# First products by row halves: q rows 0-3, k rows 0-3, q rows 4-7, k rows 4-7

### What is the reference?

```python
qkv = x @ a_w_qkv[0]                 # (256 x 1024) @ (1024 x 3072)
q, k, v = split(qkv)                 # 16 heads of 64
q, k = partial_rotary(q), partial_rotary(k)
x = LN(alpha * x + softmax(mask(q k^T / 8)) v @ a_w_o[0])
x = LN(alpha * x + (gelu(causal_conv3(x @ w_up)) * (x @ w_gate)) @ w_out)
```

### Which lines change?

The products of layer 0 take turns: q with row blocks 0 to 3, k with 0 to 3, q with 4 to 7, k with 4 to 7, and chunks are numbered and loaded in that order (`chunk_at`). The banks of x for row blocks 0 to 3 are transposed, and split, in pieces of two blocks (256 columns); the last two banks stay whole. `X_TURNS` says ahead of which product (column group, kt, st) a piece is transposed, `X_SPLITS` ahead of which chunk and piece ScalarE and VectorE split it. Warm-up matmuls go from 6, 2, 2 to 4, 5, 0. The loads of the second half of x are issued after chunk 1.

```diff
@@ -34,8 +34,10 @@
 CHUNK = 2048
 FIRST = 3
 PIECES = 4
-WARM_UP = (6, 2, 2)
-X_ORDER = (0, 2, 1, 3)
+WARM_UP = (4, 5, 0)
+X_TURNS = {(0, 0, 1): (2,), (0, 1, 0): (3,), (1, 2, 1): (4,), (1, 3, 1): (5,)}
+X_SPLITS = {(0, 0): (0,), (0, 1): (1,), (0, 2): (2,), (0, 3): (3,), (2, 0): (4, 5)}
+X_PIECES = ((0, 0, 2), (1, 0, 2), (0, 2, 2), (1, 2, 2), (0, 4, 4), (1, 4, 4))
 BATCH, STAGES = 4, 2
 COLUMNS = ((0, 0), (1, 0), (0, 1), (1, 1), (2, 0), (2, 1))
 MASKED = -1e30
@@ -112,6 +114,11 @@
     return COLUMNS.index((mat, g))
 
 
+def chunk_at(layer, cg, half):
+
+    return 2 * half + cg if layer == 0 and cg < 2 else 2 * cg + half
+
+
 def rank(cg):
 
     return sum(mat < 2 for mat, _ in COLUMNS[:cg])
@@ -131,14 +138,16 @@
     def add(step, *needs):
         after[step] = [n for n in needs if n in after]
 
-    chunk = lambda cg, kt: first_chunk + 2 * cg + kt // 4
+    chunk = lambda cg, kt: first_chunk + chunk_at(layer, cg, kt // 4)
 
     ahead = [] if A else [("proj", 1, kt, 0) for kt in range(4)]
     if A:
-        products = [("proj", 0, kt, st) for kt in range(8) for st in range(2)]
+        products = [("proj", 0, kt, st) for kt in range(4) for st in range(2)]
     else:
         products = [("proj", 0, kt, 0) for kt in range(8)] + ahead + [("proj", 0, kt, 1) for kt in range(8)]
     products += [("proj", 1, kt, st) for kt in range(4) for st in range(2) if ("proj", 1, kt, st) not in ahead]
+    if A:
+        products += [("proj", 0, kt, st) for kt in range(4, 8) for st in range(2)]
     products += [("proj", 1, kt, st) for kt in range(4, 8) for st in range(2)]
     products += [("proj", cg, 4 * h + k, st) for cg in range(2, 6) for h in range(2) for st in range(2) for k in range(4)]
 
@@ -372,9 +381,14 @@
 
         return [c for c in COLUMNS if c[0] < 2][n % 4], layer + n // 4
 
-    def x_position(n, f):
-
-        return X_ORDER.index(f) if n == 0 else f
+    def x_count(n, f):
+
+        return len(X_PIECES) + 4 * (n - 1) + f + 1
+
+    def x_part(piece):
+
+        st, k, many = X_PIECES[piece]
+        return side[2 * st + k // 4][:, k % 4 * P:(k % 4 + many) * P], slice(k, k + many), slice(st * P, (st + 1) * P)
 
     def pairs_of(n):
 
@@ -576,31 +590,32 @@
 
             for layer in range(LAYERS):
                 base = layer * LAYER_CHUNKS
-                for cg, (mat, g) in enumerate(COLUMNS):
+                for cg, h in sorted(((cg, h) for cg in range(6) for h in range(2)), key=lambda at: chunk_at(layer, *at)):
+                    mat, g = COLUMNS[cg]
                     if layer == 0:
                         w, col = a_w_qkv[0], mat * D + g * HALF
                     else:
                         w, col = (b_w_q[0], g * HALF) if mat == 0 else (w_kv_shared, (mat - 1) * D + g * HALF)
-                    for h in range(2):
-                        c = base + 2 * cg + h
...
+                    c = base + chunk_at(layer, cg, h)
...
+                            if q == 0:
+                                load_x(2)
+                    elif c < FIRST:
...
+                        if c == 1:
+                            load_x(1)
+                            load_x(3)
...
                 wo = (a_w_o if layer == 0 else b_w_o)[0]
                 for t in range(WO_CHUNKS):
                     c = base + QKV_CHUNKS + t
@@ -769,11 +784,17 @@
 
             def xT_hi_part(n, fills=range(4)):
                 for f in fills:
-                    act.wait_ge(xT_filled, 4 * n + x_position(n, f) + 1)
+                    act.wait_ge(xT_filled, x_count(n, f))
                     st, half = divmod(f, 2)
                     nc.scalar.activation(xT_hi[:, 4 * half:4 * half + 4, st * P:(st + 1) * P],
                                          side[f][:, :].rearrange("p (k q) -> p k q", k=4),
                                          ACT.Copy).then_inc(xhi_done, 1)
+
+            def x_piece_hi(piece):
+                from_bank, ks, rs = x_part(piece)
+                act.wait_ge(xT_filled, piece + 1)
+                nc.scalar.activation(xT_hi[:, ks, rs], from_bank.rearrange("p (k q) -> p k q", q=P),
+                                     ACT.Copy).then_inc(xhi_done, 1)
 
             def first_piece(c, q):
 
@@ -787,10 +808,8 @@
 
             for c in range(FIRST):
                 for q in range(PIECES):
-                    if c == 0 and q < 2:
-                        xT_hi_part(0, X_ORDER[q:q + 1])
-                    elif c == 1 and q == 0:
-                        xT_hi_part(0, X_ORDER[2:4])
+                    for piece in X_SPLITS.get((c, q), ()):
+                        x_piece_hi(piece)
                     first_piece(c, q)
             act.wait_ge(angle_done, 1)
             nc.scalar.activation(sines[:, 0], angle[:, :, :], ACT.Sin)
@@ -802,7 +821,7 @@
                         split_hi(m, rest[0])
                     elif kind == "drain":
                         (mat, g), st = COLUMNS[m], rest[0]
-                        act.wait_ge(*((first_half_done, 6 * layer + m + 1) if st == 0 else (chunk_used, base + 2 * m + 2)))
+                        act.wait_ge(*((first_half_done, 6 * layer + m + 1) if st == 0 else (chunk_used, base + chunk_at(layer, m, 1) + 1)))
                         if mat < 2 and g:
                             act.wait_ge(turned_done, 4 * layer + rank(column(mat, 0)) + 1)
                         elif mat < 2 and layer:
@@ -967,11 +986,17 @@
 
             def xT_lo_part(n, fills):
                 for f in fills:
-                    dve.wait_ge(xhi_done, 4 * n + x_position(n, f) + 1)
+                    dve.wait_ge(xhi_done, x_count(n, f))
                     st, half = divmod(f, 2)
                     part = (slice(None), slice(4 * half, 4 * half + 4), slice(st * P, (st + 1) * P))
                     nc.vector.tensor_tensor(xT_lo[part], side[f][:, :].rearrange("p (k q) -> p k q", k=4),
                                             xT_hi[part].bitcast(F32), ALU.subtract).then_inc(xlo_done, 1)
+
+            def x_piece_lo(piece):
+                from_bank, ks, rs = x_part(piece)
+                dve.wait_ge(xhi_done, piece + 1)
+                nc.vector.tensor_tensor(xT_lo[:, ks, rs], from_bank.rearrange("p (k q) -> p k q", q=P),
+                                        xT_hi[:, ks, rs].bitcast(F32), ALU.subtract).then_inc(xlo_done, 1)
 
             def residual(n, st, half):
                 add_residual(n, st, half)
...
@@ -1284,36 +1307,45 @@
             def x_transposes(n, fills=range(4)):
                 for f in fills:
                     st, half = divmod(f, 2)
-                    if n == 0:
-                        pe.wait_ge(x_in[f], 16)
-                        pe.wait_ge(consts_done, 1)
-                    else:
-                        pe.wait_ge(norm_x_done, 4 * (n - 1) + f + 1)
+                    pe.wait_ge(norm_x_done, 4 * (n - 1) + f + 1)
                     for k in range(4):
                         last = nc.tensor.transpose(side[f][:, k * P:(k + 1) * P],
                                                    xs[:, st, (4 * half + k) * P:(4 * half + k + 1) * P], ident[:, :])
                     last.then_inc(xT_filled, 1)
 
+
+            def x_piece_transposes(piece):
+                st, k, many = X_PIECES[piece]
+                into, _, _ = x_part(piece)
+                pe.wait_ge(x_in[2 * st + k // 4], 16)
+                pe.wait_ge(consts_done, 1)
+                for i in range(many):
+                    last = nc.tensor.transpose(into[:, i * P:(i + 1) * P], xs[:, st, (k + i) * P:(k + i + 1) * P],
+                                               ident[:, :])
+                last.then_inc(xT_filled, 1)
 
             pe.wait_ge(zeros_done, 1)
             for n, products in enumerate(WARM_UP):
                 for _ in range(products):
                     nc.tensor.matmul(wide[3][:, :], zeros[:, 0:P], zeros[:, :], start=True, stop=True)
                 if n < 2:
-                    x_transposes(0, X_ORDER[n:n + 1])
+                    x_piece_transposes(n)
             for layer in range(LAYERS):
                 base = layer * LAYER_CHUNKS
                 for kind, m, *rest in schedule[layer]["PE"]:
                     j = MAPS * layer + m
                     if kind == "proj":
                         cg, (kt, st) = m, rest
-                        c = base + 2 * cg + kt // 4
+                        c = base + chunk_at(layer, cg, kt // 4)
                         if layer and (cg, kt, st) in ((0, 0, 0), (1, 0, 0)):
                             x_transposes(2 * layer, (1,) if cg == 0 else (2, 3))
-                        if layer == 0 and (cg, kt, st) == (0, 2, 1):
-                            x_transposes(0, X_ORDER[2:4])
-                        if cg == 0 and kt % 4 == 0:
-                            pe.wait_ge(xlo_done, 8 * layer + x_position(2 * layer, 2 * st + kt // 4) + 1)
+                        if layer == 0 and cg < 2:
+                            for piece in X_TURNS.get((cg, kt, st), ()):
```

(35 more changed lines are left out.)

### What does the profiler show before the change?

How to read it: one execution, slowest core, us unless ns; L and a number is a source line. 1 busy time by engine, 2 the same in 40 slices (tenths; PEclk the granted TensorE clock), 3 DMA queues, 4 the chain that set the end, 5 groups by cost and what they waited for, 6 DMA issues and landing times.

```text
span 601.8 us, 8555 instructions
## 1 busy us (share of the span) xinstructions
PE 589.1 (98%) x3204; PEld 500.1 (83%) x3204; DVE 466.8 (78%) x835; ACT 322.1 (54%) x516; POOL 50.9 (8%) x84
## 2 busy tenths in 40 slices
PE   8999997999999999999999999999999999999995
PEld 6887775898888888889888888889888888888894
DVE  4889995777777887777978796778777777777776
ACT  5667771365554444556435578945545455445440
POOL 5300000400000000000030003132000000000002
PEclk9999998999999999999999999999999999999999
DMA  8897678362666676455557865442755555655601
GB/s 305 287 323 230 191 218 279 108 209 105 211 209 210 210 238 222 171 175 177 207 160 227 312 166 189 136 140 77 274 169 182 188 172 208 241 174 206 209 2 70
DMA packets 82869, 117.17 MB, mean 195 GB/s; under 512 B 11356, under 2 KB 60812, under 8 KB 82828
## 3 DMA queue, kind: packets, MB, share of 16 engines
q1 hardware_dynamic: 81388, 112.43, 56.4%
q0 software_dynamic: 1152, 4.19, 2.2%
q10 hardware_dynamic: 288, 0.00, 0.0%
HBM read 108.23 MB, written 1.05 MB: 182 GB/s over the span
## 4 chain that ended last, share of the span: by engine, by line
PE 91%; DVE 5%; DMA 2%; issue 1%; ACT 1%; SPq 1%; DVEq 0%; ACTq 0%
PE wide L1280 17%; PE wide L1281 16%; PE wide L1282 16%; PE score L1484 11%; PE score L1490 6%; PE turn L1484 5%; PE outb L1484 5%; PE outb L1490 3%; PE turn L1490 3%; DVE w_lo L956 1%; DMA spare<-turned 1%; DMA xs<-in_x 1%; DVE masked L1093 1%; PE score L1293 1%; DVE probs L1102 1%
## 5 line engine op out<-in xcount | busy, mean ns | idle before, releaser
L956 DVE TENSOR_TENSOR w_lo<-raw,w_hi 128x2048 fp32r<-128x2048 f32 (+1 forms) x120 | 211.3, 1778 | 60.7 <-ACT w_hi L764 60.7
L764 ACT ACTIVATE w_hi<-raw 128x2048 fp32r<-128x2048 f32 (+1 forms) x126 | 182.2, 1483 | 32.0 <-PE wide L1282 20.6
L1280 PE MATMUL wide<-w_hi,xT 128*128 128x512 f32 (+1 forms) x256 | 95.8, 374 | 0.3 <-DVE w_lo L1022 0.2
L1280 PE MATMUL wide<-w_hi,oT_hi 128*128 128x512 f32 x240 | 95.8, 399 | 0.0
L1281 PE MATMUL wide<-w_lo,oT_hi 128*128 128x512 f32 x240 | 94.4, 393 | 0.0
L1282 PE MATMUL wide<-w_hi,oT_lo 128*128 128x512 f32 x240 | 94.0, 392 | 0.0
L1282 PE MATMUL wide<-w_hi,xT 128*128 128x512 f32 (+1 forms) x256 | 93.1, 364 | 0.0
L1281 PE MATMUL wide<-w_lo,xT 128*128 128x512 f32 (+1 forms) x256 | 92.9, 363 | 0.0
L884 ACT ACTIVATE qT<-kT,conv_cols 128x256 f32<-128x256 f32 x36 | 21.7, 602 | 93.1 <-DVE kT L1184 93.1
L1484 PE MATMUL score<-xT,w_hi 128*128 128x512 f32 x288 | 68.3, 389 | 0.0
L1484 PEld LDWEIGHTS score<-xT,w_hi 128*128 128x128 f32 x288 | 53.9, 188 | 11.1
(11 more groups left out here) (183 smaller groups left out, 805.2 us busy)
## 6 DMA issues: line engine op xcount, KB each, us to landing
raw<-in_ffn_w_in SPq DMA_DIRECT2D x44, 1024.0 KB, 5.1
raw<-in_ffn_w_out SPq DMA_DIRECT2D x22, 1024.0 KB, 4.9
raw<-in_a_w_qkv SPq DMA_DIRECT2D x9, 1024.0 KB, 6.3
raw<-in_w_kv_shared SPq DMA_DIRECT2D x8, 1024.0 KB, 5.2
raw<-in_a_w_o SPq DMA_DIRECT2D x4, 1024.0 KB, 5.3
raw<-in_b_w_q SPq DMA_DIRECT2D x4, 1024.0 KB, 5.0
raw<-in_b_w_o SPq DMA_DIRECT2D x4, 1024.0 KB, 6.1
raw<-in_a_w_qkv SPq DMA_DIRECT2D x4, 512.0 KB, 8.1
```

The lines of the kernel that those rows point to most:

```text
L764: ins = nc.scalar.activation(w_hi[c % RING][:, part], raw[c % RAW_RING][:, part], ACT.Copy)
L956: ins = nc.vector.tensor_tensor(w_lo[c % RING][:, part], raw[c % RAW_RING][:, part], w_hi[c % RING][:, part].bitcast(F32), ALU.subtract)
L1280: nc.tensor.matmul(dst, a_hi, b_hi, start=start, stop=False, skip_group_check=True)
```

### How fast was the old version?

| | us |
|---|---|
| time, median of 3 (lowest, highest) | 604.25 (603.29, 605.12) |
| profiled execution: its own time | 603.64 |
| profiled execution: span | 601.8 |
| TensorE matmuls busy in the span | 589.1 (98%) |
| VectorE busy | 466.8 (78%) |
| ScalarE busy | 322.1 (54%) |
| start of the first product | 7.25 |
| one product (from start to start, 15.23 to 15.92 us) | 0.69 |
| w_lo of chunk 3, two halves | 21.33 to 23.69 |

### What happened to the run time?

The kernel needs nearly the same time, 0.32% more.

| | median us (lowest, highest), runs | ratio to before (95% interval) |
|---|---|---|
| before | 603.85 (601.00, 605.90), 22 | |
| changed | 605.60 (603.15, 608.63), 22 | 1.0032 (1.0020, 1.0043) |

The change makes the kernel slower by 0.32%, about 1.9 us (0.0032 x 603.85). The 95% interval leaves out 1.

What follows compares the result with a forecast made beforehand. TensorE was taken to bound the kernel here, and VectorE the end of this attention. TensorE, 2.0 us behind at the 25th product, carries that to the end: 604.25 + 2.0 = 606.3 us, range 603.9 to 608.0.

Steps and rivals of the forecast that it cites:

- The hand-over: At the 17th product: the late last x bank leaves TensorE standing about 1.4 us; start at 20.5 us, against 20.0 before.
- The second wait: At the 25th product: w_lo of chunk 3 ends at 27.3 us, so it starts at 27.4, before at 25.5.
- The gain at the front: First product some 0.4 us earlier and a 0.2 us wait gone, against about 0.4 us more of transposes.
- Carried to the end: From the 25th product to the kernel's end: the delay lasts as 2 us, VectorE having little idle time.
- the later rotary work on q: On the way to the end: q's rotary work moves later, one reason the 2 us delay lasts; no size of its own.
- The way to the other side: End of attention: earlier k and freer order let VectorE recover, cutting the 3.19 us wait by 1 us, to 603.2 us.

### Why was the prediction right?

The forecast was a kernel slower by 2 us, 606.3 us; it took 605.6 us, 0.32% (about 1.9 us) more than the one before. The main cause: the change transposes the last two of x's four banks only three products and one product ahead of the 17th product, their first use, and TensorE then stands still for 1.40 us and, one chunk of weights (eight products) later, for 1.00 us. With nothing undone but that (both banks transposed four products earlier) the two waits vanish and the kernel takes 602.76 us, 0.9983 of the time before.

**The hand-over.** Forecast: with only one product (0.69 us) between the last transpose and the first use, the chain x hi, x lo, w_hi, w_lo would leave TensorE waiting about 1.4 us, and the 17th product would start at 20.5 us. The trace shows 1.40 us of wait and 20.69 us. The chain from ScalarE's start on the bank to the product took 2.07 us (18.62 to 20.69), before 2.17 us (12.29 to 14.46). The forecast counted about 2.0 us of chain from the start of the 16th product; from there it took 2.35 us (18.34 to 20.69), as ScalarE got the bank 0.28 us after that. In the old order of products, with the same turn moved one product ahead of use, the wait was 1.57 us. So it is a matter of how much work lies between, and not of the order.

**The second wait.** Forecast: the late pieces of chunk 2 (the weights of the 17th to 24th products) push the table load and the sines in front of chunk 3's w_hi, w_lo would end at 27.3 us, and the 25th product would start at 27.4 us. It started at 27.38 us, 1.92 us later than before (25.46). With the sines taken behind chunk 3 this wait was gone and the 25th product started at 26.18 us. That the table load takes 1.28 us is what the Trainium skill, "ScalarE: Activation LUTs", section "What ACT_TABLE_LOAD costs", states (about 1283 ns, to which it adds about 1380 ns of drain for every switch to a different set); this trace agrees on the load but shows no such drain, as the first sine started 1.30 us after the load did (21.31 to 22.61 us), and the measurement decides.

**The gain at the front was mis-sized.** It was put at 0.4 us for an earlier first product, eaten by about 0.4 us of additional transposes. The first product started 0.90 us earlier (6.35 instead of 7.25): ScalarE splits two blocks of x at 4.17 us instead of a whole bank at 5.18, and so takes w_hi of the first piece at 4.76 us instead of 5.67. The 16th product started at 18.34 us, 6.35 + 15 x 0.68 + 1.79, where the forecast had 0.69 for a product and 1.4 for the transposes. Of the 1.79 us the transposes make up about the 1.4; the other 0.4 is TensorE's clock, which in this execution was still at its lower level in the first product (the run with the banks turned earlier has the same instructions up to there, and its second product started 0.40 us sooner). So the sum for the 17th product came within 0.2 us partly by luck: the earlier front (0.45 us) and the shorter product (0.15 us) were outweighed by the low clock (0.4 us) and the longer chain (0.35 us). With the waits gone the 33rd product came 1.09 us earlier than before, of which some 0.4 hangs on the early rise of the clock in that one execution, and the kernel's median was 0.17% lower (interval 0.02% to 0.32%).

**Carried to the end.** Forecast: no room absorbs the delay. The 33rd product came 2.09 us late, VectorE's last transpose ahead of the final move of probabilities 2.05 us. With other edits the same pairs are -1.09 and -1.13 us (banks turned early), 0.72 and 0.84 (sines late), 1.51 and 1.47 (old order, banks turned late). A shift at the front, early or late, goes through 60 us of attention almost unchanged.

**What was named as a help to it and was not.** The forecast counted the later rotary work on q among the reasons that the delay would last. With the banks turned early that work is as late in the order as in the change, and VectorE's last transpose still came 1.13 us earlier than before, with the front 1.09 us earlier; no cost of it shows. The way to the other side, in which the new order lets VectorE recover the delay and bring the last probabilities sooner, did not happen with the banks late (2.09 us late at the front, 2.05 at the end), nor did the order gain more than 0.04 us on the way with the banks early. TensorE's wait for the last probabilities was 2.54 us instead of 3.19 in the profiled pair, but by a faster move (4.57 us instead of 5.24) and not by VectorE.

### What carries over to other kernels?

Between the step that produces an operand and its first use, count the work that the consumer still has, and compare it with the whole chain of engines between them: here 0.69 us of matmuls against a chain of 2.07 us from ScalarE's start to the product cost 1.4 us. Look at what else stands in the same queues behind the late step, since it moves too (here a table load that had been free). When an order is changed, move its preparations along with it: with x turned four products earlier the changed kernel went from 0.32% slower than before to 0.17% faster. How much of that last gain is the new order, and how much the two-block pieces, the warm-ups or the loads that came with it, no run separates.

### What did the runs show of the hardware?

TensorE's clock after the wait for the last probabilities. Four of the five profiled executions fell to the lower level of 1.2 GHz (matmuls 0.43 us apart) for a stretch behind that wait, the waits being 3.19, 2.71, 3.99 and 2.70 us; the fifth, the changed kernel's with 2.54 us, did not. The Trainium skill, "TensorE: Matmul & The Clock Gate", section "Part 1: The HAM clock gate", says that throttled is the default state and that activity releases it; the four traces agree, in that each low stretch came behind a wait and ended while TensorE was busy. Before (granted clock 0.51 from 100.5 to 104 us), the stretch cost 1.6 us, which is nearly the size of the effect under study: single profiles of kernels this close can't be compared by their spans. It isn't the cause of the slowdown, as the changed kernel's runs had a mean granted clock of 0.994 in the median, those of before 0.993. The move ahead of that wait differs between the five profiled executions by about as much: 5.24 us before, 4.57 changed, 4.81, 6.08 and 4.61 in the three experiments.

At the very start, matmuls 0.43 us apart went over to 0.23 us at different moments in kernels with the same instructions up to there: the changed kernel's profile near 6.9 us, that with the banks turned early near 5.1 us. Its second product started 0.40 us earlier for that (7.23 and 7.63 us). The profile's granted clock reads 1.00 over the whole of this stretch; the spacing of the matmuls shows the level, the column does not.
